# Four fp32 weight units in the front of a hybrid decoder step, split into high and low halves again

**Profile.** How to read it: one execution, slowest core, us unless ns; L and a number is a source line. 1 busy time by engine, 2 the same in 40 slices (tenths; PEclk the granted TensorE clock), 3 DMA queues, 4 the chain that set the end, 5 groups by cost and what they waited for, 6 DMA issues and landing times.

```text
span 630.7 us, 6484 instructions; the slowest of 8 cores (629.4 to 630.7 us)
## 1 busy us (share of the span) xinstructions
PE 593.9 (94%) x2524; PEld 359.9 (57%) x2524; DVE 493.1 (78%) x417; ACT 424.1 (67%) x353; POOL 69.3 (11%) x63
## 2 busy tenths in 40 slices
PE   6899999999899999999999999999999999999994
PEld 6787657675565555566566546545555444445452
DVE  2998898878667988979879779769777677777775
ACT  3755787658676868777687676677666656565663
POOL 1371100000110000021040032014000000000001
PEclk8999999999799989999999999999999999999998
DMA  8988952647789999999999999999999999999981
GB/s 240 329 308 239 315 171 78 202 135 251 243 261 303 326 334 340 335 337 330 336 335 338 335 334 337 330 336 338 340 334 338 336 334 333 338 334 341 331 261 35
DMA packets 29102, 185.24 MB, mean 294 GB/s; under 512 B 3319, under 2 KB 3607, under 8 KB 9480
## 3 DMA queue, kind: packets, MB, share of 16 engines
q1 hardware_dynamic: 27768, 181.23, 86.9%
q0 software_dynamic: 928, 2.65, 1.6%
q10 hardware_dynamic: 376, 0.95, 0.6%
HBM read 184.04 MB, written 0.78 MB: 293 GB/s over the span
## 4 chain that ended last, share of the span: by engine, by line
PE 48%; DMA 35%; DVE 11%; ACT 4%; issue 2%; POOL 0%; ACTq 0%; DVEq 0%
DMA raw<-w_down 28%; PE ps L517 10%; PE ps L514 9%; PE ps L512 9%; PE ps L586 9%; DMA raw<-w_up 4%; DVE raw_lo L940 4%; DVE x_lo L1169 4%; PE ps L550 3%; PE ps L538 3%; ACT w_hi L727 2%; PE ps L598 2%; DMA raw<-x_cols 2%; PE ps L556 1%; DMA windows<-windows 1%
## 5 line engine op out<-in xcount | busy, mean ns | idle before, releaser
L940 DVE TENSOR_TENSOR raw_lo<-raw,w_hi 128x2048 fp32r<-128x2048 f32 x160 | 369.3, 2321 | 95.5 <-ACT w_hi L727 95.1
L727 ACT ACTIVATE w_hi<-raw 128x2048 fp32r<-128x2048 f32 x160 | 305.4, 1918 | 140.1 <-DMA raw<-w_down 74.8
L517 PE MATMUL ps<-raw_lo,f_hi 128*68 128x512 f32 x252 | 71.2, 405 | 7.7 <-DVE raw_lo L940 6.5
L517 PE MATMUL ps<-raw_lo,x_hi 128*68 128x512 f32 x256 | 70.6, 398 | 1.6 <-DVE raw_lo L940 1.0
L512 PE MATMUL ps<-w_hi,f_hi 128*68 128x512 f32 x252 | 69.2, 397 | 2.9 <-ACT w_hi L727 2.7
L512 PE MATMUL ps<-w_hi,x_hi 128*68 128x512 f32 x256 | 70.0, 396 | 0.6 <-ACT w_hi L727 0.6
L514 PE MATMUL ps<-w_hi,x_lo 128*68 128x512 f32 x256 | 70.3, 397 | 0.0
L514 PE MATMUL ps<-w_hi,f_lo 128*68 128x512 f32 x252 | 68.4, 393 | 0.0
L517 PEld LDWEIGHTS ps<-raw_lo,f_hi 128*68 128x68 f32 x252 | 30.7, 138 | 45.4 <-DVE raw_lo L940 31.9
L495 POOL TENSOR_TENSOR f_rows<-f_rows 68x512 f32<-68x512 f32 x16 | 32.9, 2079 | 195.4 <-ACT f_rows L799 195.4
L517 PEld LDWEIGHTS ps<-raw_lo,x_hi 128*68 128x68 f32 x256 | 34.8, 140 | 29.1 <-DVE raw_lo L940 7.6
(11 more groups left out here) (185 smaller groups left out, 605.0 us busy)
## 6 DMA issues: line engine op xcount, KB each, us to landing
raw<-w_up SPq DMA_DIRECT2D x64, 1024.0 KB, 20.6
raw<-w_down SPq DMA_DIRECT2D x63, 1024.0 KB, 29.3
raw<-w_in SPq DMA_DIRECT2D x16, 1024.0 KB, 9.6
raw<-w_out SPq DMA_DIRECT2D x16, 1024.0 KB, 8.4
raw<-w_ux SPq DMA_DIRECT2D x5, 1024.0 KB, 14.5
raw<-w_first SPq DMA_DIRECT2D x4, 768.0 KB, 14.7
raw<-x_cols SPq DMA_DIRECT2D x3, 1024.0 KB, 18.8
w_rg<-w_rg POOLq DMA_DIRECT2D x8, 128.0 KB, 7.2
```

Source lines behind the costliest of these rows:

```text
L517: mm = pe.matmul(ps[0:rows, bank + c, :], high, wl[:, c * BANK:(c + 1) * BANK], start=False, stop=last)
L727: act.activation(split_of(w)[0], raw_of(w), ACT.Copy).then_inc(hi_ready, 1)
L940: dve.tensor_tensor(low, raw_of(w), high.bitcast(F32), ALU.subtract).then_inc(lo_ready, 1)
```

**Timings so far.**

- timed runs: 635.38 and 677.33 us, median 656.36 us
- profiled execution: 632.54 us; its span 630.7 us
- span of the 8 cores: 629.4 to 630.7 us, granted clock 0.982 to 0.985
- PE, PEld: 593.9 us (94%), 359.9 us (57%)
- DVE, ACT, POOL: 493.1 us (78%), 424.1 us (67%), 69.3 us (11%)
- HBM read: 184.04 MB, 293 GB/s over the span

**Task.**

```python
h = rmsnorm(x, norm_mix_g)                       # D = 2048
proj = einsum('btd,de->bte', h, w_in)            # 3 x 1024 columns: u_x, u_gate, u_pool
xc, new_conv = causal_conv(u_x, conv_buf, conv_w, conv_b)
hs, h_last = rg_lru(xc, ...)                     # gates by 8 heads of 128 x 128, a scan over positions
y_lru = hs * gelu(u_gate)
y_pool, new_pool = pool_mix(u_pool, ...)         # windows 2, 4, 8, 16, then w_pool by 4 groups
x = x + concat(y_lru, y_pool) @ w_out            # 2048 x 2048
f = relu(rmsnorm(x, norm_mlp_g) @ w_up)          # 2048 x 8192
x = x + (f * f) @ w_down                         # 8192 x 2048
y = rmsnorm(x, norm_final_g)
```

**Patch.**

`WHOLE` keeps only the pooling matrix. The units `po` 5 and 7 and `ga` 5 and 7 (numbers 11, 15, 21 and 24 in the stream) are split by ScalarE and VectorE and multiplied by `project`, as the other units of their kind are. `project_whole`, the buffer `x_own`, its four copies and the waits on them go. The semaphore counts follow, since `halves` counts the units that are split.

```diff
--- before.py
+++ after.py
@@ -90,9 +90,7 @@
 GATE_AT = [(5, 0), (6, 1), (7, 0), (9, 0), (11, 0), (14, 0), (16, 0), (19, 0)]
 UX_BANK = [0, 1, 5, 4, 0, 1, 0, 1]
 
-WHOLE_PAIRS = (5, 7)
-OWN_K = [2 * n + i for n in WHOLE_PAIRS for i in range(2)]
-WHOLE = [INDEX["wp", 0]] + [INDEX[kind, n] for kind in ("po", "ga") for n in WHOLE_PAIRS]
+WHOLE = [INDEX["wp", 0]]
 
 TOGETHER = 3
 FIRST = TOGETHER * BANK
@@ -217,7 +215,6 @@
         place("ones", [P, P], F32, gate_at)
         assert place("w_rg", [P, GATE_SLOTS, 2, P], F32, gate_at + 1024) <= at[0]
         place("rstd", [P, COLS])
-        place("x_own", [P, len(OWN_K), GROWS])
         place("vec", [P, VECTORS])
         place("ident", [P, P])
         place("h_own", [P, HEADS, T])
@@ -244,7 +241,7 @@
         square_sums, x_rows, x2, g_final = b["square_sums"], b["x_rows"], b["x2"], b["g_final"]
         x2_hi, x2_lo, rstd, vec = b["x2_hi"], b["x2_lo"], b["rstd"], b["vec"]
         windows, ident, ones, h_own, lasts = b["windows"], b["ident"], b["ones"], b["h_own"], b["lasts"]
-        conv_base, from_old, x_own = b["conv_base"], b["from_old"], b["x_own"]
+        conv_base, from_old = b["conv_base"], b["from_old"]
         lru_c, half_bias, tiny, row_col, halo_norm = b["lru_c"], b["half_bias"], b["tiny"], b["row_col"], b["halo_norm"]
         ps = ctx.enter_context(nc.psum_tensor("ps", [P, 8, BANK], F32))
 
@@ -267,7 +264,6 @@
         first_hi, first_lo = sem("first_hi"), sem("first_lo")
         x_hi_ready, x_lo_ready, x_squared, squares_folded = (
             sem("x_hi_ready"), sem("x_lo_ready"), sem("x_squared"), sem("squares_folded"))
-        x_own_ready = sem("x_own_ready")
         pairs_added, half_summed, eps_set = sem("pairs_added"), sem("half_summed"), sem("eps_set")
         ones_set, pads_set, log_ready, exp_ready, col_rstd_ready, spread, rstd_ready = (
             sem("ones_set"), sem("pads_set"), sem("log_ready"), sem("exp_ready"), sem("col_rstd_ready"),
@@ -527,18 +523,6 @@
                     pe.wait_ge(last_lo, c + 1)
                     pe.matmul(ps[0:T, c, :], high, bank_part(wl, c), start=False, stop=True).then_inc(last_used, 1)
 
-            def project_whole(w, n, bank):
-
-                whole = raw_of(w).rearrange("p (i e) -> p i e", i=2)
-                pe.wait_ge(*landed(LOAD_OF["w", w]))
-                pe.wait_ge(x_own_ready, len(OWN_K))
-                for i in range(2):
-                    k = 2 * n + i
-                    for c in range(2):
-                        mm = pe.matmul(ps[0:GROWS, bank + c, :], x_own[:, OWN_K.index(k), :], whole[:, i, c * BANK:(c + 1) * BANK],
-                                       start=(k == 0), stop=(k == KC - 1))
-                mm.then_inc(unit_used, 1)
-
             def project(w, n, bank):
 
                 wh, wl = (v.rearrange("p (i e) -> p i e", i=2) for v in split_of(w))
@@ -678,7 +662,7 @@
                     if (kind, n) == ("ga", 0):
                         pe.wait_ge(rstd_ready, 1)
                         pe.wait_ge(ext_ready, 4)
-                    (project_whole if w in WHOLE else project)(w, n, 4 if kind == "ga" else 6)
+                    project(w, n, 4 if kind == "ga" else 6)
                 elif kind == "wp":
                     pool_product(w)
                 elif kind == "out":
@@ -826,18 +810,8 @@
                 act.activation(x_hi[:, k, :], raw_slot(LOAD_OF["x", r])[:, i * COLS:(i + 1) * COLS], ACT.Copy,
                                scale=column("g_mix", k)).then_inc(x_hi_ready, 1)
 
-            def keep_own(r):
-                for k in OWN_K:
-                    if k // X_PER == r:
-                        at = k % X_PER * COLS
-                        act.activation(x_own[:, OWN_K.index(k), :], raw_slot(LOAD_OF["x", r])[:, at + HALO_AT:at + COLS], ACT.Copy,
-                                       scale=column("g_mix", k)).then_inc(x_own_ready, 1)
-
             def square(r):
                 act.wait_ge(x_lo_ready, X_PER * (r + 1))
-                kept = sum(k // X_PER <= r for k in OWN_K)
-                if kept > 0:
-                    act.wait_ge(x_own_ready, kept)
                 act.activation(raw_slot(LOAD_OF["x", r]), raw_slot(LOAD_OF["x", r]), ACT.Square).then_inc(x_squared, 1)
 
             first_high(0, slice(0, BANK))
@@ -850,7 +824,6 @@
                 first_high(r, slice(0, FIRST))
                 for i in range(X_PER):
                     x_high(r, i)
-                keep_own(r)
                 square(r - 1)
             def first_logs():
                 act.wait_ge(spread, 1)
```

**Forecast.** TensorE was taken to bound the front, loads the rest. 3 to 4.5 us given back, less about 1 us, made 2 to 3 us: 632.5 to about 630 us profiled; predicted 631 us, range 624 to 656 us.

**Effect.** New time over old: 1.0052, so slower.

| | before | after |
|---|---|---|
| median of the timed runs | 634.0 us (42 runs) | 637.48 us (43 runs) |
| ratio, 95% interval | 1 | 1.0052 [1.0039, 1.0066] |
| profiled execution, its span | 632.54, 630.7 us | 636.13, 634.1 us |
| spans of the 8 cores | 629.4 to 630.7 us | 627.2 to 634.1 us |
| DVE, ACT busy | 493.1, 424.1 us | 500.8, 430.5 us |

What follows compares the result with a forecast made beforehand.

Steps and rivals of the forecast that it cites:

- the upper part of that range: Whole kernel: the range 624 to 656 us reached high because two timed runs of before lay 42 us apart.
- That TensorE sets the front, the loads set what follows, and the front's shift reaches the end: TensorE limits up to about 185 us; loads limit from 240 us at 335 GB/s, gains only starting that stretch earlier.
- Most of it fits into idle time: Front: four added splits, 7.7 us of ScalarE and 9.2 us of VectorE, mostly run while TensorE is busy.
- The strongest way to the other side: All four splits in series with TensorE's products, VectorE being late: 16.8 us less 3, about 646 us; slower by over 2%: 0.05.
- That three units give back 0.7 us each: TensorE's chain: three units at 3.43 us in plain fp32 take 2.74 us in halves, giving back 0.7 us each.
- The first gate unit: TensorE, just behind a stall at lower clock: 5.69 us becomes 3 to 5 us in halves, giving 1 to 2.5 us.
- The 1 us to be lost near 180 us: ScalarE runs extra split, pooling output, two further splits and gate rows one behind the other, losing about 1 us of gain.
- The sum: Whole kernel: 3 to 4.5 us of TensorE's time, less about 1 us lost, was given as 2 to 3 us.
- the forecast gain: Whole kernel: 2 to 3 us off the 632.5 us of the profiled execution, to about 630 us.

**Why the prediction was wrong.**

The main cause is one split in the wrong place. The change made ScalarE split unit 15 of the stream. That split stands in ScalarE's program ahead of the first tap of convolution 5 (the first of the convolution's four terms, which ScalarE computes for VectorE), and it waits for a high buffer that TensorE frees only when unit 12 is done. ScalarE idled 5.79 us in front of it, the tap came 6.9 us later, and TensorE waited 2.73 us for the gate products that hang on that convolution. With this split alone the kernel took 1.0051 times the kernel before [1.0019, 1.0083], the whole loss of the change (1.0052); with all four splits but the tap placed ahead of this one it took 0.9993 [0.9973, 1.0014]. The measured 637.48 us lies inside the stated 624 to 656 us, but the upper part of that range was there for the scatter of two timed runs and not for a loss of this kind: that is luck, and the forecast went the wrong way.

- **That TensorE sets the front, the loads set what follows, and the front's shift reaches the end** held in the main. On core 3 the changed kernel loaded 1.4 MB less from 100 to 200 us, 4.2 us at the later rate of 335 GB/s, and that core's span was 3.1 us longer. Not every core follows: core 6 reached the gate rows (the gate projection, copied out by ScalarE at the end of the front) 0.9 us later than before, counted from its first `ux` unit, and yet its span was 3.0 us shorter; why stays open.
- **"Most of it fits into idle time"** is the step that failed. The added splits were weighed by their length, 1.92 us of ScalarE and 2.29 us of VectorE each, and as length they do fit: with three of the four units in halves the time was 0.9995 of before, and with all four and the tap moved 0.9993. What did not fit was a wait. A split holds a place in ScalarE's program from the moment it is reached until one of three high buffers comes free, and the tap that had stood next was held with it. The constants were in the code: the tap is placed behind the step of unit 15, which had no split, and a split waits for the unit three places before it.
- **The strongest way to the other side** named four splits in series because VectorE is late, 16.8 us. The real way was one split, and ScalarE's order.
- **The clock added to the loss on some cores.** The forecast had no term for a lower clock behind an added wait. With the wait, the granted clock on core 0 from 128 to 136 us was 0.79 where it had been 1.00, and the gate products and the next unit took 1.9 us longer. On core 3, with the same wait, they took 0.2 us longer. On core 0 the wait and what followed make 4.6 us, on core 3 3.0 us. With the tap placed ahead of the split, without the wait, the clock there was 1.00 on all eight cores.
- **That three units give back 0.7 us each**, 3.43 us of TensorE in plain fp32 against 2.74 us in halves, held for two. Unit 11 gave nothing back: VectorE now makes the low halves of units 11 and 12 one after the other (4.49 us), so unit 12's products wait 1.03 us and then run 0.24 us longer. In sum units 11 and 12 take 0.6 us more than before, which eats what unit 15 saves: with the tap ahead of the split TensorE reached the end of the third gate unit 102.5 us after its first `ux` unit, as before.
- **The first gate unit**, forecast at 3 to 5 us for 5.69, took 4.31 us on core 0. It follows TensorE's wait for the transfer of the pooling windows and went from 2.8 us on core 6, where the granted clock from 170 to 175 us was 1.00, to 5.1 us on core 4, where it was 0.50.
- **The 1 us to be lost near 180 us** did not come: on all eight cores ScalarE's extra split had ended before the pooling output was ready, with 0.75 to 1.6 us of idle time between, and on core 0 the last split before the gate rows waited only for TensorE. The sum had a small slip besides: 3 to 4.5 us less 1 is 2 to 3.5 us, not 2 to 3.

What is left of the forecast gain is small. With the tap ahead of the split the slowest core reached the gate rows 1.6 us earlier than before, in one profiled execution of each. The time moved by -0.4 us, with an interval from -1.7 to 0.9 us, so whether that gain is real stays open. Whether the 1.03 us wait at unit 12 costs the end anything was not tried alone; with three units in halves, without the long wait but with this one, TensorE came 0.6 us later than before to the end of the third gate unit, and the time was not measurably longer.

**What to carry to other kernels.**

Cost an added instruction on an in-order engine not by its length alone: look up what it waits for and when that comes, and which instruction stands behind it, for whoever needs that one waits too. Where work is placed "after step n" by hand-set constants, a step that used to be empty is part of the schedule; when it gets an instruction, move what stood behind it ahead of it. Here one constant, one step earlier, took back the whole loss.

**What the runs showed of the hardware.**

Behind the wait of 2.73 us on TensorE the granted clock was lower on some cores and not on others of the same execution: from 128 to 136 us it was 0.79 on cores 0, 2 and 4, 0.81 on core 6, 0.87 on core 7, and 1.00 on cores 1, 3 and 5. In the two kernels without this wait (all four splits with the tap ahead, and three of the four units in halves) it was 1.00 on all eight cores. With unit 15 alone in halves, the four products behind the wait took 3.64 us on core 3, about twice the 1.72 us that they take without it, as at the lower of the two levels (1.2 instead of 2.4 GHz). So a stall of the same length cost 3.0 us on core 3 of the changed kernel and 4.6 us on core 0, which had the longest span. The lower clock did not decide that alone: core 6 had it too, and the shortest span.
